# A hybrid mixer layer (RG-LRU, GLA, memory attention): feature-major GLA, convolution from PSUM, SiLU gates, DMA transposes and a new order of all stages

**Profile.** The page is one execution under the profiler, slowest core; times in us unless marked ns, Lnnn a source line. Parts: engine busy times, 40 slices in busy tenths (PEclk is TensorE's granted clock), DMA queues, the critical chain, the costliest instruction groups (busy, mean ns, idle before and its releaser), DMA issues.

```text
span 1942.0 us, 28512 instructions; the slowest of 8 cores (1936.2 to 1942.0 us)
## 1 busy us (share of the span) xinstructions
PE 1248.2 (64%) x7456; PEld 808.2 (42%) x7456; DVE 835.9 (43%) x1566; ACT 1026.5 (53%) x1906; POOL 840.6 (43%) x1740
## 2 busy tenths in 40 slices
PE   0026567676848676775867767585767677585774
PEld 0014444444535453443534444453535354353442
DVE  1111635435363534545353544535353453635354
ACT  2325755555475555556465555547555555646443
POOL 0004544534544544444544453453454444454442
PEclk9997777787867777786877778786787878787777
DMA  8940002010010101001010101002020200102010
GB/s 265 321 151 28 12 1 66 1 55 12 10 57 1 66 1 66 1 26 40 1 66 1 66 1 51 16 1 66 1 66 1 66 1 22 45 1 66 1 44 22
DMA packets 19327, 86.63 MB, mean 45 GB/s; under 512 B 2001, under 2 KB 2018, under 8 KB 18146
## 3 DMA queue, kind: packets, MB, share of 16 engines
q1 hardware_dynamic: 19170, 84.81, 13.4%
HBM read 68.03 MB, written 16.78 MB: 44 GB/s over the span
## 4 chain that ended last, share of the span: by engine, by line
PE 34%; ACT 27%; issue 17%; POOL 8%; DVE 7%; DMA 5%; ACTq 1%; DVEq 0%; POOLq 0%; SPq 0%
PE pb L212 11%; PE pb L233 7%; PE pb L328 5%; ACT L470 4%; POOL lu L836 3%; DMA stg<-w_in 3%; POOL LT L834 3%; ACT ltr L470 2%; ACT SG L453 2%; ACT L516 2%; ACT HT L441 2%; ACT lm L484 2%; ACT lm L476 2%; PE pb L264 2%; PE ptb L317 2%
## 5 line engine op out<-in xcount | busy, mean ns | idle before, releaser
L212 PE MATMUL pb<-HT,W 128*128 128x256 bf16 (+1 forms) x3712 | 571.4, 321 | 35.0 <-ACT HT L441 21.9
L212 PEld LDWEIGHTS pb<-HT,W 128*128 128x128 bf16 (+1 forms) x3712 | 422.0, 115 | 164.8 <-issue 47.4
L836 POOL TENSOR_TENSOR lu<-lu,LT 128x256 f32<-128x256 f32 x384 | 280.3, 730 | 58.0 <-POOL LT L834 1.4
L644 DVE SCALAR_TENSOR_TENSOR SG<-SG,pb 128x512 bf16<-128x512 bf16 x128 | 87.7, 685 | 341.4 <-ACT SG L453 341.3
L328 PE MATMUL pb<-W,YT 128*128 128x512 bf16 x1024 | 226.5, 382 | 8.4 <-POOL YT L866 8.4
L834 POOL TENSOR_SCALAR LT<-lu,PV 128x256 f32<-128x256 f32 x384 | 193.6, 504 | 44.0 <-POOL lu L836 44.0
L429 ACT ACTIVATE hb<-xl 128x1024 bf16<-128x1024 f32 x64 | 67.4, 1054 | 220.3 <-DVE xl L737 213.0
L651 DVE SCALAR_TENSOR_TENSOR liu<-lti,lu 128x256 bf16<-128x256 f32 x128 | 76.2, 596 | 244.5 <-ACT lti L471 243.1
L828 POOL COPY lu<-UH 128x3 f32<-128x3 f32 x128 | 23.8, 186 | 344.3 <-ACT lu L460 338.0
L328 PEld LDWEIGHTS pb<-W,YT 128*128 128x128 bf16 x1024 | 100.8, 99 | 128.4 <-issue 12.7
L856 POOL COPY HST<-lh 128x1 f32<-128x1 f32 x128 | 26.0, 203 | 281.7 <-DVE lh L665 281.7
(11 more groups left out here) (121 smaller groups left out, 2268.7 us busy)
## 6 DMA issues: line engine op xcount, KB each, us to landing
xl<-x SPq DMA_DIRECT2D x64, 512.0 KB, 5.2
stg<-w_in SPq DMA_DIRECT2D x8, 2312.0 KB, 12.1
out<-xl SPq DMA_DIRECT2D x32, 512.0 KB, 2.7
stg<-w_out SPq DMA_DIRECT2D x4, 2048.0 KB, 10.9
stg<-w_mem_kv SPq DMA_DIRECT2D x2, 2048.0 KB, 11.2
MX<-mem SPq DMA_DIRECT2D x2, 512.0 KB, 7.7
FGB<-fgb SPq DMA_DIRECT2D x1, 512.0 KB, 5.4
stg<-wa SPq DMA_DIRECT2D x1, 512.0 KB, 6.7
```

The costliest lines, as they stand in the source:

```text
L212: m = e.matmul(out=PB[b][0:width, off:off + T], lhsT=W1[:, dc, col:col + width], rhs=HT[:, dc, :], start=(dc == 0), stop=(dc == 7))
L644: e.scalar_tensor_tensor(out=SG[:, 2 * p:2 * p + 2, :], in0=SG[:, 2 * p:2 * p + 2, :], scalar=1.0, in1=PB[b][:, 0:2 * T].rearrange("p (c t ...
L836: e.tensor_tensor(out=lu[:, :], in0=lu[:, :], in1=LT[:, :], op=ALU.add).then_inc(p_cs, 1)
```

**Timings so far.**

| | us |
|---|---|
| median of 3 runs | 1947.09 |
| lowest | 1945.56 |
| profiled execution, its own time | 1943.48 |
| its span, slowest core | 1942.0 |
| busy: PE, ACT, POOL, DVE | 1248.2, 1026.5, 840.6, 835.9 |

**Reference program.**

```python
h = rms_norm(x, norm_g[l]); proj = h @ w_in[l]          # 1024 -> 4624
u_lru, q_gla, k_gla, v_gla, g_lr, q_xa, gate = jnp.split(proj, split_points, axis=-1)
u = causal_depthwise_conv(u_lru, conv_w[l], conv_b[l])   # width 4
# RG-LRU: r, i = sigmoid(u @ w_a + b_a), sigmoid(u @ w_i + b_i), per head of 128
#   a = exp(-8 r softplus(-lam)); bx = sqrt(1 - a^2) * i * u; h_t = a_t h_(t-1) + bx_t
# GLA: 4 heads, d_k 64, d_v 128, chunks of 64; log_alpha = log_sigmoid(g_lr @ w_g2 + b_g) / 16
#   cum = cumsum(log_alpha) in a chunk; att = tril(q exp(cum) . k exp(-cum)); state decays over chunks
#   o = att @ v + q exp(cum) @ state; RMS norm per head
# memory: softmax(q_xa . k_mem / sqrt(128)) @ v_mem, 4 heads of 128, 256 memory tokens
y = jnp.concatenate([y_lru, y_gla, y_xa], axis=-1) * jax.nn.silu(gate)   # 2048 wide
x = x + y @ w_out[l]
return rms_norm(x, final_norm_g)
```

**Patch.** All five programs are rewritten. What each tile does now:

- HT has two buffers with 16 columns ahead of the tile; POOL copies the last three positions of the tile before there (`halo`). `u` is a product over 259 columns, and the convolution reads its four shifts from the PSUM bank: ACT makes the first tap with bias (`tap0`), DVE three multiply-adds for one block or two in turn (`taps`). POOL only casts (`cast`).
- The norm: ACT squares (`sqa`), DVE applies the root and the norm weight (`xn`), and from tile 2 on a DMA transpose on SP's queue writes HT (`trx`). Tiles 0 and 1 still go through PE and ACT (`tr`, `hte`).
- Gates by one SiLU activation (`silu`), written where the output product reads them; each branch multiplies its result into that tile in place. SGL (LRU gates) has two buffers, SGX one.
- LRU: tanh of the input gate stays in PSUM; root by pairs of blocks (`ea`, `em`: square, `el`: Ln, `ex`: Exp of 512 columns); POOL multiplies (`bx`) and applies the gate (`y`).
- GLA is feature-major: the low-rank product is packed into four column strips (`glr`), the logits come from one f32 product (`lo`), softplus on 512 columns (`nx`, `enx`, `lnx`, `cum`), the cumulative sum is a DVE scan that restarts each 64 columns (`cscan`), two exponentials (`eqk`); q and k are taken from PSUM (`qz`, `kd`). The keys reach positions-on-partitions by a DMA transpose (`trk`); `kv` forms four 64 x 64-strip products per head and half, `upd` updates the state and `sbf` casts it.
- Memory attention by positions: `sc`, row maximum by DVE (`mx`), exponential with bias and accumulated sum (`pe_`), DVE normalises (`nrm`), a DMA transpose (`tp`), `pvm`, `yxa`.
- PSUM: two rings of four banks, RA for u, gates, v, xq, LRU gates and output, RB for GLA and memory attention. A bank that DVE reads last is released by the semaphore of that result.
- The weights are laid out on the host in pieces and cast to bf16 by the DMA itself, on POOL's queue (`w1l`, `wkvl`, `w2l`), without a staging tile; the norm weight is applied to x (`xn`), not to W1. W2 shares memory with the setup tiles and is loaded once keys and values of the memory are formed.
- Tiles 0 and 1 have an order of their own, written out; from tile 2 on a loop issues, in tile t, also the rest of tile t - 1.

The order in that loop on ScalarE (t' is t - 1): tap0 0, 1; glrc; tap0 2; gln, gex (t', 0); sqa of t + 1 twice; tap0 3; silu 0, 1; vc 0; gln, gex (t', 1); th 0, 1, 2; ea, em, el, ex 0; th 3; ea, em, el, ex 1; vc 1; enx; lnx; xc 0; tap0 4, 5; eqk; sqo (t', 0); pe_(0, 0); th 4, 5; xc 1; ea, em, el, ex 2; pe_(0, 1); tap0 6, 7; sqo (t', 1); silu 2, 4; th 6, 7; ea, em, el, ex 3; pe_(1, 0), (1, 1); silu 5; gsq 0; silu 3, 6, 7; gsq 1.

On VectorE: taps 0 and 1, 2; ygla (t', 0); taps 3; ygla (t', 1); iu 0; yxa (t', 1); iu 1; nx; iu 2; scan 0; iu 3; scan 1; res (t', 0, 0); scan 2; cum; cscan; scan 3; taps 4 and 5; res (t', 0, 1); mx (0, 0); xn(t + 1, 0); qz; kd; xn(t + 1, 1); mask 0; fin (t', 0); res (t', 1, 0); mask 1; iu 4, 5; mx (0, 1); upd 0, 1; taps 6; upd 2, 3; res (t', 1, 1); nrm 0; taps 7; mx (1, 0), (1, 1); iu 6; fin (t', 1); iu 7; scan 4, 5; nrm 1; scan 6, 7; yxa 0.

On TensorE: u 0, 1; glr; u 2; g 0; u 3; g 1; v 0; ones (t', 1); lg 0 to 3; pvm (t', 1); lo; v 1; out (t', 0, 0); xq 0; out (t', 0, 1); u 4, 5; out (t', 1, 0); sc (0, 0); q; k; lg 4, 5; xq 1; att 0, 1; sc (0, 1); out (t', 1, 1); kv; u 6, 7; g 2; sc (1, 0), (1, 1); g 4; lg 6, 7; g 5, 3; o 0, 1; g 6, 7; pvm 0; ones 0.

The diff, cut to the functions that carry these parts and SP's loop:

```diff
-TOK, MM, OB, TB = (0, 1), (2, 3, 4, 5), (6,), (7,)
+RA, RB, RT = (0, 1, 2, 3), (4, 5, 6, 7), (7,)
...
+            def u(t, c):
+                b = begin(("u", t, c), RA)
+                last_ht[t] = ("u", t, c)
+                if t:
+                    e.wait_ge(p_halo, t)
+                w1(P_L + c // 4)
+                ht_ready(t)
                 for dc in range(8):
+                    m = e.matmul(out=PB[b][:, 0:T + 3], lhsT=W1[:, P_L + c // 4, dc, (c % 4) * 128:(c % 4 + 1) * 128], rhs=HT[t % 2][:, dc, HALO - 3:HALO + T], start=(dc == 0), stop=(dc == 7))
+                m.then_inc(full[b], 1)
...
+            def kv(t):
+                bs = [begin(("kv", t, hf), RB, (d_upd, NCH * t + 3 + hf)) for hf in range(2)]
+                e.wait_ge(s_ktm, 16 * (t + 1))
+                for j in range(NSUB):
+                    e.wait_ge(*released("v", t, j))
+                    for h in range(4):
+                        kc, hh = h // 2, h % 2
+                        for hf in range(2):
+                            tp = slice(hf * 64, (hf + 1) * 64)
+                            m = e.matmul(out=PB[bs[hf]][hh * 64:(hh + 1) * 64, (2 * j + kc) * 128:(2 * j + kc + 1) * 128], lhsT=KTM[tp, 2 * kc + j, hh * 64:(hh + 1) * 64], rhs=VT[j][tp, h * 128:(h + 1) * 128], start=True, stop=True, tile_position=(hf * 64, hh * 64))
+                            if j == NSUB - 1 and h == 3:
+                                m.then_inc(full[bs[hf]], 1)
...
+            def out(t, j, nh):
+                b = begin(("out", t, j, nh), RA, (d_add, NSUB * t + j + 1) if nh else None)
+                for fc in range(16):
+                    if fc == 0:
+                        e.wait_ge(y_lru, 8 * (t + 1))
+                        e.wait_ge(ld_w2, 16 * 3)
+                    if fc == 8:
+                        e.wait_ge(y_gla, NSUB * t + j + 1)
+                        e.wait_ge(d_w2g, 2)
+                    if fc == 12:
+                        e.wait_ge(y_xa, NSUB * t + j + 1)
+                    sg, i = gate_buf(t, fc)
+                    m = e.matmul(out=PB[b][:, :], lhsT=sg[:, i, j * 128:(j + 1) * 128], rhs=W2[:, fc, nh * 512:(nh + 1) * 512], start=(fc == 0), stop=(fc == 15))
+                m.then_inc(full[b], 1)
...
+            def tap0(t, c):
+                n = 8 * t + c
+                b, _ = slot["u", t, c]
+                e.wait_ge(*filled("u", t, c))
+                if n >= 4:
+                    e.wait_ge(*released("lg", (n - 4) // 8, (n - 4) % 8))
+                e.activation(out=LU[:, n % 4, :], in_=PB[b][:, 3:3 + T], func=AF.Identity, scale=pv(PV_CONVW + 4 * c + 3), bias=pv(PV_CONVB + c)).then_inc(a_tap0, 1)
...
+            def th(t, c):
+                n = 8 * t + c
+                np_ = n // 2
+                b, _ = slot["lg", t, c]
+                e.wait_ge(*filled("lg", t, c))
+                if np_ >= 3:
+                    e.wait_ge(d_scan, 2 * (np_ - 2))
+                e.activation(out=LA[:, np_ % 3, n % 2, :], in_=PB[b][:, 0:T], func=AF.Tanh, scale=0.5, bias=dp(c)).then_inc(a_tr, 1)
+                e.activation(out=PB[b][:, T:2 * T], in_=PB[b][:, T:2 * T], func=AF.Tanh, scale=0.5, bias=dp(8 + c)).then_inc(a_ti, 1)
...
+            def ea(t, q):
+                np_ = 4 * t + q
+                for i in range(2):
+                    c = 2 * q + i
+                    e.wait_ge(a_tr, 8 * t + c + 1)
+                    e.activation(out=LA[:, np_ % 3, i, :], in_=LA[:, np_ % 3, i, :], func=AF.Exp, scale=dp(16 + c), bias=dp(16 + c)).then_inc(a_ea, 1)
...
+            def em(t, q):
+                np_ = 4 * t + q
+                e.wait_ge(a_ea, 2 * (np_ + 1))
+                if np_ >= 2:
+                    e.wait_ge(y_lru, 2 * (np_ - 1))
+                e.activation(out=LM[:, np_ % 2, :, :], in_=LA[:, np_ % 3, :, :], func=AF.Square).then_inc(a_sq, 1)
...
+            def el(t, q):
+                np_ = 4 * t + q
+                e.wait_ge(a_sq, np_ + 1)
+                e.activation(out=LM[:, np_ % 2, :, :], in_=LM[:, np_ % 2, :, :], func=AF.Ln, scale=-0.25, bias=0.25).then_inc(a_lnm, 1)
...
+            def ex(t, q):
+                np_ = 4 * t + q
+                e.wait_ge(a_lnm, np_ + 1)
+                e.activation(out=LM[:, np_ % 2, :, :], in_=LM[:, np_ % 2, :, :], func=AF.Exp, scale=0.5).then_inc(a_exm, 1)
...
+            def silu(t, p):
+                b, _ = slot["g", t, p]
+                e.wait_ge(*filled("g", t, p))
+                if p < 4 and t >= 2:
+                    e.wait_ge(*filled("out", t - 2, NSUB - 1, 1))
+                if p >= 4 and t >= 1:
+                    e.wait_ge(*filled("out", t - 1, NSUB - 1, 1))
+                sg, i = gate_buf(t, 2 * p)
+                e.activation(out=sg[:, i:i + 2, :], in_=PB[b][:, :].rearrange("p (c t) -> p c t", c=2), func=AF.Silu).then_inc(free[b], 1)
...
+            def pe_(t, j, hp):
                 m = NSUB * t + j
+                b, _ = slot["sc", t, j, hp]
+                e.wait_ge(d_mx, 2 * m + hp + 1)
                 if m:
+                    e.wait_ge(s_pt, 16 * m)
+                for hh in range(2):
+                    i = 4 * (m % 2) + 2 * hp + hh
+                    a = e.activation(out=P[:, 2 * hp + hh, :], in_=PB[b][:, hh * MEM:(hh + 1) * MEM], func=AF.Exp, bias=NM[:, i:i + 1], accum_out=SMX[:, i:i + 1])
+                a.then_inc(free[b], 1)
...
+            def taps(t, *cs):
+                for i, kk in enumerate((2, 1, 0)):
+                    for c in cs:
+                        n = 8 * t + c
+                        b, _ = slot["u", t, c]
+                        first = 8 * t + cs[0]
+                        if i == 0:
+                            e.wait_ge(a_tap0, n + 1)
+                        else:
+                            e.wait_ge(d_tap, 2 * first + (i - 1) * len(cs) + (n - first) + 1)
+                        m = e.scalar_tensor_tensor(out=LU[:, n % 4, :], in0=PB[b][:, kk:kk + T], scalar=pv(PV_CONVW + 4 * c + kk), in1=LU[:, n % 4, :], op0=ALU.mult, op1=ALU.add)
+                        if i < 2:
+                            m.then_inc(d_tap, 1)
+                        else:
+                            m.then_inc(free[b], 1)
...
+            def cum(t):
+                b, n = slot["lo", t]
+                e.wait_ge(a_lnx, t + 1)
+                e.scalar_tensor_tensor(out=CUM[:, :, :], in0=PB[b][:, :].rearrange("p (c t) -> p c t", c=2), scalar=-1.0, in1=NX[:, :, :], op0=ALU.mult, op1=ALU.max).then_inc(free[b], 1)
...
+            def cscan(t):
+                e.wait_ge(*released("lo", t))
+                e.tensor_tensor_scan(out=CUM[:, :, :].rearrange("p c t -> p (c t)"), data0=CST[:, C_RM:C_RM + 512], data1=CUM[:, :, :].rearrange("p c t -> p (c t)"), initial=0.0, op0=ALU.mult, op1=ALU.add).then_inc(d_cum, 1)
...
+            def kd(t):
+                b, n = slot["k", t]
+                e.wait_ge(*filled("k", t))
+                e.wait_ge(a_ek, t + 1)
+                if t:
+                    e.wait_ge(*filled("att", t - 1, NSUB - 1))
+                    e.wait_ge(s_ktm, 16 * t)
+                e.tensor_tensor(out=KD[:, :, :], in0=PB[b][:, :].rearrange("p (c t) -> p c t", c=2), in1=CUM[:, :, :], op=ALU.mult).then_inc(d_kd, 1)
...
+            def nrm(t, j):
+                m = NSUB * t + j
+                i = 4 * (m % 2)
+                for hp in range(2):
+                    e.wait_ge(*released("sc", t, j, hp))
+                e.reciprocal(out=RC[:, :], in_=SMX[:, i:i + 4]).then_inc(d_rc, 1)
+                e.wait_ge(d_rc, m + 1)
+                for h in range(4):
+                    a = e.tensor_scalar(out=P[:, h, :], in0=P[:, h, :], scalar1=RC[:, h:h + 1], scalar2=None, op0=ALU.mult)
+                a.then_inc(d_nrm, 1)
...
+            def cast(t, c):
+                n = 8 * t + c
+                e.wait_ge(*released("u", t, c))
+                if n >= 4:
+                    e.wait_ge(*filled("lg", (n - 4) // 8, (n - 4) % 8))
+                e.tensor_copy(out=UB[:, n % 4, :], in_=LU[:, n % 4, :]).then_inc(p_ub, 1)
...
+            def bx(t, c):
+                n = 8 * t + c
+                np_ = n // 2
+                e.wait_ge(a_exm, np_ + 1)
+                e.wait_ge(*released("lg", t, c))
+                e.tensor_tensor(out=LM[:, np_ % 2, n % 2, :], in0=LM[:, np_ % 2, n % 2, :], in1=IU[:, np_ % 3, n % 2, :], op=ALU.mult).then_inc(p_bx, 1)
...
+            def w1l(p):
+                e.dma_start(out=W1[:, p, :, :].rearrange("p c n -> p (c n)"), in_=w1_d[p]).then_inc(ld_w1[p], 16)
...
+            def w2l(r):
+                if r == 3:
+                    e.wait_ge(d_w2g, 2)
+                else:
+                    e.wait_ge(*filled("mk", 1))
+                    e.wait_ge(*filled("mv", 1))
+                e.dma_start(out=W2[:, 4 * r:4 * r + 4, :].rearrange("p c n -> p (c n)"), in_=w2_d[r]).then_inc(ld_w2, 16)
...
+            def trx(t, j):
+                e.wait_ge(d_xn, NSUB * t + j + 1)
+                e.wait_ge(*filled(*last_ht[t - 2]))
```

(33 more changed lines are left out.)

2063 lines of the change are left out of this document (1266 added, 797 removed).

**Outcome.** Change in run time: -33.7%.

The changed kernel takes 1293.0 us at the median (1289.26 to 1332.92) against 1948.2 us before; the ratio is 0.6635, 95% interval 0.6626 to 0.6644. The forecast was 1270 us. Its total came out near by luck: the start took 73 us longer than forecast and the 14 tiles 48 us less, as the trace shows.

A forecast was written before the change was run, and what follows sets the result against it. The kernel before was taken as bound by a chain walking from engine to engine, no engine full. Forecast: start 167 + 14 tiles x 76 + end 36 = 1267 us span, 1270 us measured; range 1155 to 1385 (0.58), 1140 to 1470 (about 0.8).

The forecast's parts named there:

- Start: Before the loop: first products near 20 us, first output product at 128 us, loop from about 167 us.
- The price of the casting loads: Weight loading: 38 MB cast by DMA no slower than now, at 321 GB/s, the last arriving at 125 us.
- The tile: Each of 14 loop tiles: ACT's 58.3 us plus waits of 5, 5, 3 and 5 us, 76 us.
- (a): Tile's start: PE, having waited for ACT's square and for banks, runs g0, u3, g1, v0 slowly; 5 us.
- (b): Middle of the tile: ACT waits for DVE's scans, taps, residual add and row maximum; 5 us.
- (c): Behind the keys' transpose: kv, four state updates, three taps and the last residual stand ahead of sqo; 3 us.
- (d): Across the tile: a dozen other handovers at 0.4 us each; 5 us.
- the rival of a double price: ACT's table switches cost twice their load, adding 16.7 us a tile: 93 us a tile, 1505 us; chance 0.03.
- the late rival: DMA transposes land at 14 us, so (c) grows by 20: 96 us a tile, 1547 us; chance 0.12.
- the slower side: Transposes move element by element; beyond 24.9 us each the kernel is slower than before; chance 0.04.
- The rival in which mixed clock makes PE the bound: Short idle gaps keep PE's clock mixed in the loop: 86 us a tile, 1407 us; chance 0.12.
- End: After the loop: last output products, 7.6 us behind them, last GLA norm half and its PV; 36 us.

The follow-up runs named there:

- start_kt: start with tile 0's keys alone transposed by PE and copied by ACT instead of by a DMA; 1266.4 us, ratio 0.6509.
- s1_first: The changed kernel with tile 0's copies, taps and first LRU gates ahead of the squares of tile 1 and the memory; 1289.8 us, ratio 0.6634.
- f1_ones: The changed kernel with the GLA norm's second half next to its first, its product in the other bank ring, two table loads fewer; 1227.3 us, ratio 0.6311.
- bt_tables: The changed kernel with the first two pairs of the LRU's decay in one batch, 10 table loads a tile instead of 12; 1291.8 us, ratio 0.6646.
- f2_res: The changed kernel with two of DVE's four residual additions, res(t-1,1,0) and res(t-1,1,1), earlier in the loop; 1244.3 us, ratio 0.6396.
- all2: all1 plus bt_tables' batch, two table loads a tile fewer; 1229.2 us, ratio 0.6314.
- all5: all1 plus start_kt's transpose, four tanh first in the batch (8 table loads, not 10), and iu(t,3) ahead of scan(t,0); 1141.4 us, ratio 0.5877.
- all1: The changed kernel with the edits of start, f1_ones and f2_res together; 1170.1 us, ratio 0.6028.
- start: s1_first plus the memory tokens' keys and values ahead of tile 0's last gates and attention, W2's loads moved forward; 1280.1 us, ratio 0.6581.

**Why the prediction came out as it did, step by step.**

**Start: failed, by 73 us.** The loop was to start at 167 us and started at 239.6. Two of the prediction's own signs say the same: the first products did not come before 30 us, and the first output product came later than 150 us. Three terms of that step were wrong. First products "near 20 us" started at 52.65: ACT's copies of tile 0 were queued behind the squares of tile 1, whose last x landed at 47.9 (33 late). The first output product, set by W2 at 128 us, started at 186.5: from the first products I left 108 us, and it took 134 (26 late), and 131 in start_kt, where neither the keys nor W2 are waited for last: tiles 0 and 1 fill an empty pipeline, and that chain had no price in the sum. And tile 1 behind it took 53 instead of 39 us (14 late). The three do not add up as prices: s1_first takes back 20 us of the first and wins nothing. The price of the casting loads held: until 98 us some 31 MB of f32 source were read (9 pieces of W1 and two of WKV of 2.1 MB each, WAI, the memory, the rows, seven row blocks of x, one load W2G), about 320 GB/s against the 321 before (the 197 GB/s of the row from 16 to 98 us counts the weights by the bf16 bytes that arrive). But they were not one stream: W2 lies where the weights of the memory tokens lay, and is loaded only behind their keys and values, hence the empty DMA engines from 98 to 139 us, a wait in the code that the step overlooked, though the change lists it. Of the 73 us, start_kt takes back 23; the rest stays open.

**The tile: 72.6 instead of 76 us, so 48 less over 14 tiles.** The engines' sums were near: ACT 57.4 in the window against 58.3, with 12 table loads, PE 58.1 against 62, DVE 42.0 against 47.7, POOL 22.7 against 26. The waits were less well placed. (a) 5 us for a slow start of PE: not there. g0 to v0 ran at 1.00; the slow place is pvm behind the GLA norm, 4.55 us of standing and the slow products after it, worth 4.3 to 4.5 us by f1_ones, though that edit also took two loads away, and bt_tables, which takes away two others, prices such loads at nothing. The size was near by luck: the place and the reason, banks at the start of the tile, were wrong. (b) and (c) 5 and 3 us of ACT waiting for DVE's residual additions: the mechanism was there, 5.7 us for the two squares instead of 8; f2_res moved the additions that the second square waits for. (d) 5 us for handovers: six waits for u make 5.7. In all ACT waited 14.3 us instead of 18. (The stated range has a slip: tiles of 84 us give 167 + 14 x 84 + 36 = 1379 us, not 1385.)

**What was named as bound.** I built the tile on ACT's work plus its waits. bt_tables shows that this was bookkeeping, not the path: 2.57 us of ACT less changed nothing, while closing PE's gaps shortened the tile: by 4.3 us in f1_ones, which aimed at a wait and slow clock of 6.8 us together, and by 3.4 us in f2_res, which aimed at 4.6. PE's 55 us at 1.00 and 16.7 us of gaps and slow clock make the same 71.7. The tile's sum came near because the two engines are level, not because its path was the right one.

**Table loads.** The price held: 1283 ns each, with at most 0.08 us ahead of it in the tile shown and 0.02 behind, so the rival of a double price is out. The count was 12, the lower of the two named: there is no load between SiLU and the tanh behind it. But then a load stands ahead of the exp that follows (L631, x16), and the Ln behind that exp has none. The reading that there is none between exp and either was wrong already before: in the earlier trace rows a load stands between the exp of L514 and the Ln of L516. The Trainium skill ("ScalarE: Activation LUTs", section Table sets: the hidden batching unit) has exp in one set with tanh and in another with ln, which the trace agrees with: there is no load between tanh and exp of one pair, and none between exp and Ln where L631's load stands ahead of them. Its rule of batching by set bought nothing in bt_tables, came with a loss of 56 us in all2, and with a gain of 1.5 us a tile in all5, once DVE's order followed; its 2.7 us a switch are 1.28 here.

**Transposes.** 4 us each was right in the loop; the packets, the queue's line and the median landings of the kernel after (as the earlier trace rows):

```profile
DMA packets 89772, 90.25 MB, mean 70 GB/s; under 512 B 74144, under 2 KB 74528, under 8 KB 87584
...
q1 hardware_dynamic: 87184, 73.06, 22.5%
...
xl<-x SPq DMA_DIRECT2D x64, 512.0 KB, 4.5
out<-xl SPq DMA_DIRECT2D x32, 512.0 KB, 3.4
...
PT<-P SPq DMA_TRANSPOSE x32, 2.8
ht<-hb SPq DMA_TRANSPOSE x28, 4.7
KTM<-KD SPq DMA_TRANSPOSE x16, 3.8
```

In the loop the late rival (14 us) is out, and so is the slower side (24.9 us), but at the start lateness came true: 11 us for the keys of tile 0 in the kernel after, 19 and 29 when they were issued earlier into the loads, and 13.2 for a P issued at 147.1 us beside W2's loads. The Trainium skill ("Advanced Engine Details and Errata", section X-Bar Transpose (TRN2)) calls these transposes as fast as regular DMAs; the trace agrees only in the order of size: 256 KB land in 2.8 us (P) and 4.7 us (hb), beside 512 KB in 3.4 us (store) and 4.5 us (load), and the 0.7 us estimated from its 350 to 400 GB/s are not reached by any (the fastest 256 KB took 2.7 us).

**PE's clock.** The rival in which mixed clock makes PE the bound at 86 us a tile did not come; two slow stretches are left in the tile shown, and none in all1's on the core shown (four other cores have one, near 0.50). The third level of the Trainium skill ("TensorE: Matmul & The Clock Gate", section Part 1: The HAM clock gate), 13/16, which would have made PE's part 66 us, does not appear in all1's window, where no core has less than 0.97.

**End: held.** 34 us against 36.

**What to carry to other kernels.**

Where two engines are level, as here, either one's sum can come near the tile's time, but an edit is priced by the wait that it removes: look which engine's gap ends at the instruction, and what stands ahead of its releaser in that queue. A gap on PE can cost more than its length: the 4.55 us ahead of pvm were followed by 2.2 us of slow clock. At the start of a kernel, price the first tile as a chain of its own, and look which small transfer runs among the weight loads.

**What the runs showed of the hardware that was not expected.**

- A transpose of 128 KB that lands in 3.8 us in the loop took 11.0, 19.3 and 28.8 us when it was issued, at 92.9, 83.6 and 82.3 us, into running casting loads on another queue; it landed at 104, 103 and 111 us. In the first two cases the loads were nearly through by then. In start, where W2's first pieces (issued at 93.3 us) kept them going, the DMA view from 90 to 106 us counts 371 packets of the casting queue and 390 of SP's queue, about one for one, of some 7 KB and 0.3 KB. So the transpose was not held back until the loads ended; its many small packets went one beside each large one, about 24 in each us. In the kernel after, 299 went from 100 to 102 us, when the loads were running out.
- The small packets of the transposes did not cost what a mean packet cost before: the mean of the queue is 22.5% x 16 x 1289.6 us / 87,184 = 53 ns, against 217 ns, and 74,144 packets are under 512 bytes. The count behind the upper bound of 14 us was about right (1024 for 256 KB makes 69,632 for all transposes); the time of one was not.
- Behind two waits of 1.22 and 1.54 us on PE, with 0.38 us of products between them, came a slow stretch (0.59), while single waits of 1.6 and 1.8 us elsewhere in the tile left the clock at 1.00.
